# Attention's schedule in slots of four pieces in place of two, in a decoder layer on one core

## The diff under test

A slot holds four pieces of each sort (PER = 4) in place of two; LEAD goes from 9 slots to 4, and the values follow their scores one slot later (DEEP = 1), not two. The transposed shift of a full unit is made one slot ahead of its scores (C: three), after the scores of that slot and before its maxima, and VectorE copies it in the same slot, ahead of the result batches. `pt`, the exponentiated pieces, has 8 buffers in place of 6, for which `maskc` moves. The PSUM banks stay as they are.

```diff
--- before.py
+++ after.py
@@ -94,7 +94,7 @@
 class Plan:
 
 
-    LEAD, DEEP = 9, 2
+    PER, LEAD, DEEP, BUFS = 4, 4, 1, 8
 
     def __init__(self):
         self.units = []
@@ -108,13 +108,13 @@
         for n, x in enumerate(self.units):
             x.n, x.slot = n, slot
             for k in range(len(x.m)):
-                self.m_at.setdefault(slot - self.LEAD + k // 2, []).append((x, k))
-            self.tp_at.setdefault(slot - self.LEAD + (len(x.m) - 1) // 2 + 1, []).append(x)
+                self.m_at.setdefault(slot - self.LEAD + k // self.PER, []).append((x, k))
+            self.tp_at.setdefault(slot - (3 if x.kind == "C" else 1), []).append(x)
             for k, (c, *_) in enumerate(x.s):
-                self.s_at.setdefault(slot + k // 2, []).append((x, k))
+                self.s_at.setdefault(slot + k // self.PER, []).append((x, k))
                 if k + 1 == len(x.s) or x.s[k + 1][0] != c:
-                    self.out_at.setdefault(slot + k // 2 + self.DEEP + 1, []).append((x, c))
-            slot += len(x.s) // 2
+                    self.out_at.setdefault(slot + k // self.PER + self.DEEP + 1, []).append((x, c))
+            slot += (len(x.s) + self.PER - 1) // self.PER
         for f, x in enumerate(self.full):
             x.set = f % 3
         for x in self.units:
@@ -123,11 +123,11 @@
         self.end = slot + self.DEEP + 2
         use = piece = cuts = 0
         for t in range(self.first, self.end):
+            for x in self.tp_at.get(t, ()):
+                x.tp_use = use
+                use += 1
             for x, k in self.m_at.get(t, ()):
                 x.m_use = [*(x.m_use if k else []), use]
-                use += 1
-            for x in self.tp_at.get(t, ()):
-                x.tp_use = use
                 use += 1
             for x, k in self.s_at.get(t, ()):
                 x.s_no = [*(x.s_no if k else []), piece]
@@ -267,8 +267,8 @@
         tmp = at("tmp", [P, NT, HD], f32, ZB + 56 * KB)
         shr = at("shr", [8, 3, P], f32r, ZB + 58 * KB)
         identr, trimr = (at(n, [P, P], f32r, ZB + 60 * KB + 512 * k) for k, n in enumerate(("identr", "trimr")))
-        pt = at("pt", [P, 6, 512], f32, ZE)
-        maskc = at("maskc", [P, SEQ], f32r, ZE + 12 * KB)
+        pt = at("pt", [P, 8, 512], f32, ZE)
+        maskc = at("maskc", [P, SEQ], f32r, ZD + 16 * KB)
         FX = at("FX", [P, FOX_H, SEQ], f32, ZD)
         od = at("od", [P, NT, DIFF_H, HD], f32, ZE + 16 * KB)
         ot = at("ot", [P, 2, 6 * P], f32, ZE + 24 * KB)
@@ -735,7 +735,7 @@
                 if what is None:
                     return
                 c, _, _, nt = x.s[k]
-                b = x.s_no[k] % 6
+                b = x.s_no[k] % PLAN.BUFS
                 pool.wait_ge(p_ready, x.s_no[k] + 1)
                 if what[0] == "near":
                     o = pt[:, b, 0:P]
@@ -952,19 +952,19 @@
                 c, j, t0, nt = x.s[k]
                 n = x.s_no[k]
                 act.wait_ge(s_ready, n + 1)
-                if n >= 6:
-                    act.wait_ge(pv_done, n - 5)
+                if n >= PLAN.BUFS:
+                    act.wait_ge(pv_done, n - PLAN.BUFS + 1)
                 if x.kind == "C":
-                    ins = nc.scalar.activation(pt[0:HD, n % 6, :], PS[0:HD, n % 4, :], ACT.Exp,
+                    ins = nc.scalar.activation(pt[0:HD, n % PLAN.BUFS, :], PS[0:HD, n % 4, :], ACT.Exp,
                                                scale=C("slopes", x.head, x.head + 1)[0:HD],
                                                bias=C("cb", 2 * x.head + c, 2 * x.head + c + 1)[0:HD])
                 elif x.kind == "F":
-                    ins = nc.scalar.activation(pt[:, n % 6, 0:nt * P], PS[:, n % 4, 0:nt * P], ACT.Exp,
+                    ins = nc.scalar.activation(pt[:, n % PLAN.BUFS, 0:nt * P], PS[:, n % 4, 0:nt * P], ACT.Exp,
                                                bias=ncum[:, j, x.head:x.head + 1])
                 else:
                     h = x.head + (NSA_H if x.kind == "D" else 0)
                     w = 8 * h + j - 4 * c + 4
-                    ins = nc.scalar.activation(pt[:, n % 6, 0:nt * P], PS[:, n % 4, 0:nt * P], ACT.Exp,
+                    ins = nc.scalar.activation(pt[:, n % PLAN.BUFS, 0:nt * P], PS[:, n % 4, 0:nt * P], ACT.Exp,
                                                scale=C("slopes", h, h + 1), bias=C("kb", w, w + 1))
                 ins.then_inc(p_ready, 1)
 
@@ -1346,10 +1346,10 @@
                 dve.wait_ge(dq_done, i + 1)
 
             for slot_ in SLOTS:
+                for x in PLAN.tp_at.get(slot_, ()):
+                    shift_rows(x)
                 for x, c in PLAN.out_at.get(slot_, ()):
                     out_batch(x, c)
-                for x in PLAN.tp_at.get(slot_ - 1, ()):
-                    shift_rows(x)
                 for x, k in PLAN.m_at.get(slot_, ()):
                     maxima(x, k)
                     if k + 1 == len(x.m):
@@ -1766,7 +1766,7 @@
                     t = t0 + q
                     for h in range(2):
                         ins = mm(PS[h * HD:(h + 1) * HD, 6 + b % 2, (t % 4) * VW:(t % 4 + 1) * VW],
-                                 pt[0:rows, n % 6, q * P + h * HD:q * P + (h + 1) * HD],
+                                 pt[0:rows, n % PLAN.BUFS, q * P + h * HD:q * P + (h + 1) * HD],
                                  vcm[:, x.g, :] if x.kind == "C" else V[:, vh, j, :],
                                  start=first and q == 0, stop=x.kind == "C" or j == t, skip_group_check=True)
                 ins.then_inc(pv_done, 1)
@@ -1774,12 +1774,12 @@
             for slot_ in SLOTS:
                 for x, k in PLAN.s_at.get(slot_, ()):
                     scores(x, k)
+                for x in PLAN.tp_at.get(slot_, ()):
+                    shift_T(x)
                 for x, k in PLAN.m_at.get(slot_, ()):
                     max_pass(x, k)
                 for x, k in PLAN.s_at.get(slot_ - PLAN.DEEP, ()):
                     values(x, k)
-                for x in PLAN.tp_at.get(slot_, ()):
-                    shift_T(x)
 
             pe_.wait_ge(o_free, PLAN.batches)
 
```

## The computation

```python
s = jnp.einsum('bhqd,bhkd->bhqk', qb, kh) * scale + bias   # bias by head group
p = _masked_softmax(s, mask)
o = jnp.einsum('bhqk,bhkd->bhqd', p, vh)
```

## The kernel as it stood

| | |
|---|---|
| time, median of 3 | 1388.54 us (1386.72 to 1392.5) |
| profiled execution: time, span | 1391.93 us, 1390.1 us |
| busy over the span: PE, DVE, ACT, POOL | 86%, 45%, 29%, 14% |
| 480 to 560 us: PE, DVE, ACT, POOL busy | 76.51, 55.49, 40.39, 15.78 us |
| granted clock there | 0.95 |
| attention on PE | from about 370 to 785 us |
| PE waiting for the shift row's DMA (`q<-shr`), L1750, in attention | 24.6 us in 2 waits |
| PE waiting for VectorE's maxima, L1721 and L1714 | 5.2 us and 7.0 us |

### One profiled run, no edit

One profiled execution on the slowest core, in us unless ns is written; L12 is line 12 of the kernel. 1 busy time (PEld: TensorE's weight loads), 2 busy tenths in 40 slices (PEclk: granted clock), 3 DMA queues, 4 the chain that ended last, 5 costly groups with the idle time before them and its releaser, 6 DMA issues.

```text
span 1390.1 us, 22563 instructions
## 1 busy us (share of the span) xinstructions
PE 1197.7 (86%) x8298; PEld 867.8 (62%) x8298; DVE 626.0 (45%) x1567; ACT 399.4 (29%) x716; POOL 195.8 (14%) x445
## 2 busy tenths in 40 slices
PE   2899899994497999999999899937999999999840
PEld 1889788783376787788777688833444444445410
DVE  3330444322265567765677433362333333334318
ACT  5221112220254455444576322201111111111103
POOL 3020000002011112111272100001000000000014
PEclk9999999996699799999999999958999999999975
DMA  7010754327647355445321322272999999999527
GB/s 304 23 46 31 248 157 164 135 100 196 218 111 224 85 118 127 102 100 126 101 67 48 123 99 83 73 318 96 363 370 371 369 367 368 364 368 369 217 82 297
DMA packets 71482, 261.60 MB, mean 188 GB/s; under 512 B 20928, under 2 KB 29408, under 8 KB 61792
## 3 DMA queue, kind: packets, MB, share of 16 engines
q1 hardware_dynamic: 59584, 217.37, 47.3%
q0 software_dynamic: 7056, 25.69, 4.9%
q10 hardware_dynamic: 4752, 17.30, 3.1%
HBM read 206.71 MB, written 53.48 MB: 187 GB/s over the span
## 4 chain that ended last, share of the span: by engine, by line
PE 76%; DVE 9%; DMA 5%; SPq 4%; issue 3%; POOL 2%; ACT 1%; ACTq 0%; POOLq 0%; DVEq 0%
PE PS L1878 16%; PE PS L1628 11%; PE PS L1768 9%; PE PS L1893 8%; PE PS L1818 7%; PE PS L1617 5%; PE PS L1750 4%; PE PS L1721 4%; PE PS L1751 3%; PE PS L1870 2%; DMA q<-shr 2%; SPq L603 2%; PE PS L1744 1%; SPq L582 1%; DMA wst<-in_wt 1%
## 5 line engine op out<-in xcount | busy, mean ns | idle before, releaser
L1878 PE MATMUL PS<-wgu,XT 128*128 128x512 f32 x512 | 228.3, 600 | 4.0 <-DVE XT L1511 3.1
L967 ACT ACTIVATE pt<-PS,cst 128x512 f32<-128x512 f32 (+3 forms) x288 | 172.5, 650 | 199.9 <-PE PS L1751 169.3
L1274 DVE CUSTOM_DVE_ANT_0 junkm<-PS,cst 128x512 f32<-128x512 f32 (+3 forms) x288 | 143.4, 533 | 118.2 <-PE PS L1721 115.1
L1878 PEld LDWEIGHTS PS<-wgu,XT 128*128 128x128 f32 x512 | 98.5, 193 | 127.9 <-issue 125.6
L1768 PE MATMUL PS<-V,pt 128*64 128x65 f32 x3840 | 157.3, 234 | 0.0
L1768 PEld LDWEIGHTS PS<-V,pt 128*64 128x64 f32 x3840 | 133.6, 145 | 34.0 <-issue 22.5
L1721 PE MATMUL PS<-k,q 128*128 128x128 f32 (+3 forms) x336 | 97.6, 370 | 26.3 <-POOL maskc L762 15.1
L1750 PE MATMUL PS<-q,k 128*128 128x512 f32 (+1 forms) x240 | 96.0, 408 | 24.6 <-DMA q<-shr 24.6
L1893 PE MATMUL PS<-wdn,aT 128*128 128x512 f32 x256 | 115.4, 594 | 1.9 <-ACT aT L822 1.9
L742 POOL TENSOR_SCALAR_AFFINE_SELECT pt<-pt 128x128 f32<-128x128 f32 x224 | 67.6, 304 | 294.3 <-ACT pt L967 244.4
L1628 PE MATMUL PS<-hTh,wth 128*128 128x512 f32 x256 | 102.5, 401 | 4.7 <-DVE wtl L1122 4.7
(11 more groups left out here) (268 smaller groups left out, 1767.6 us busy)
## 6 DMA issues: line engine op xcount, KB each, us to landing
wgu<-in_wgu SPq DMA_DIRECT2D x33, 2048.0 KB, 11.0
wdn<-in_wdn SPq DMA_DIRECT2D x33, 1024.0 KB, 13.3
Y_d<-YO ACTq DMA_DIRECT2D x33, 512.0 KB, 11.0
q<-T_d SPq DMA_DIRECT2D x60, 256.0 KB, 4.3
k<-T_d SPq DMA_DIRECT2D x60, 256.0 KB, 5.5
wst<-in_wt SPq DMA_DIRECT2D x16, 512.0 KB, 5.9
T_d<-thi SPq DMA_DIRECT2D x16, 512.0 KB, 2.6
T_d<-tlo SPq DMA_DIRECT2D x16, 512.0 KB, 3.8
```

The source lines that it names most:

```text
L967: ins = nc.scalar.activation(pt[:, n % 6, 0:nt * P], PS[:, n % 4, 0:nt * P], ACT.Exp, scale=C("slopes", h, h + 1), bias=C("kb", w, w + 1))
L1274: V_.tensor_tensor_reduce(out=junkm[:, n % 2, 0:L], in0=PS[:, bank, 0:L], in1=tab, scale=1.0, scalar=-3e38, op0=ALU.add, op1=ALU.max, accu ...
L1878: ins = mm(PS[:, 2 + p, :], XT[:, p, c, :], wgu[q][:, c, :], start=(c == 0), stop=(c == KC - 1))
```

## Forecast, written ahead of the run

TensorE, about 95% busy in attention, was taken to set the time there. Stalls 71 us plus result batches 12, less phase changes 18 and transfers 5, add 60 us: 1448 us, range 1412 to 1485.

## Timing with the edit

The edit cost 4.7% of the run time.

The changed kernel took 1452.26 us (1451.65 to 1462.18, 4 runs), the kernel before beside it 1389.18 us: a ratio of 1.0469 (95% interval 1.0419 to 1.0519), 63 us more.

The account below looks back on a forecast made before the run.

Parts of the forecast that it names:

- The stall of a slot: Attention's maximum passes: third and fourth wait for VectorE on two banks, mean 0.85 us in 84 slots, 71 us added.
- The result batch behind the copy of the shift row: In 16 attention slots VectorE copies the shift row and writes a 1.3 us batch before the maxima: 12 us added.
- What the longer slots give back: Attention on TensorE: 84 fewer slots save 0.22 us each, 18 us; transfers get more time, perhaps 5 us of waits.
- The DMA of the shift row: Attention: longer slots give transfers more time, perhaps 5 us of waits; at best row-transfer waits mostly vanish, 15 us.
- The strongest way to a faster kernel: Attention: phase changes give 34 us, row-transfer waits 15, stalls cost only 38: 1378 us; chance 0.06 for faster by over 0.5%.

## Looking back

### Why the prediction was right, and where its terms were off

The prediction was 1448 us with a slower kernel nearly certain; 1452 us was measured, a ratio of 1.0469. Its chain held: four maximum passes in a row stall on two banks, and longer slots give back less than that. That the sum came out within 4 us is partly luck, as it left out costs and gains of about the same size.

**The main cause of the slower kernel is the four maximum passes in a row on two PSUM banks.** In the program's order the third pass waits until VectorE has read the first, and the value products stand behind the fourth, so they can't fill the gap. TensorE's waits for VectorE's maxima rose from 5.2 us to 67.7 us. When two of the four passes were moved behind the value products, and nothing else changed, the time fell from 1.0469 to 1.0061 of the kernel before (57 of 63 us). When only the maxima of the kernel before were taken in fours, it became 92 us slower (1485.68 us against 1393.01). The Trainium skill, page "PSUM — Partial Sum Buffer", section "Summary: rules for kernel authors", says that PSUM is to be read in another bank than the one a matmul writes, guarded by a semaphore for each bank. The kernel does this, and in the trace the third pass begins at 528.64, right behind VectorE's end on its bank at 528.58; no run here shows what would come of the bank being written earlier.

One run does not fit so simply. With the changed plan, but TensorE going through each slot as two scores, two maxima, two values, twice over, no four passes follow each other, and yet it took 1440.39 us (1.0364) where 1395 had been expected. Its maxima's phase is 115.3 us against 192.5 in the changed kernel, so most of the stall is gone there too; what it lost instead is put, by estimate, at 21 us of lower clock and 16 of other waits.

- **The stall of a slot**, predicted as 0.85 us in 84 slots (71 us) from a pass's start, VectorE's start 0.43 us later and its 0.69 us. The step is right: the third pass began 1.23 us after the first in a slot of the changed kernel, where about 1.2 was said. TensorE's time in the maxima's phase grew by 104.8 us (87.7 to 192.5). Less the two items that follow (20 and 18 us), some 67 us are left for this term, 0.8 us a slot, an estimate.
- **The result batch behind the copy of the shift row**, predicted as 12 us in 16 slots. With the transposed shift ahead of the scores the changed kernel was faster by 0.0145 of the time before, 20 us. Some 8 of them are a cost that was left out: the transposed shift takes one of the two banks, so that in 27 places the second pass also waited, 7.9 us in all. The other 12 are as predicted.
- **Left out: more than one batch ahead of the maxima.** In seven slots VectorE writes two result batches one after the other before it takes a maximum, and the four passes take 3.2 us; in three more its work for group C stands there, and they take 4.5 to 4.8 us. Beside the 1.83 us of a plain slot that is 18 us, which the prediction put at nothing. With two maxima moved behind the values these ten slots still wait 14.6 us, nearly all of the 14.8 us that TensorE then waits for maxima.
- **What the longer slots give back**, predicted as 18 us of phase changes and 5 us of transfers. In TensorE's timeline scores and values shrank by 44.2 us (156.8 to 128.3 and 167.1 to 151.4). To part changes of phase from waits and clock, I took for phases of the same width the duration that a quarter of them don't exceed: with it for every phase, scores and values would be 274.7 us before and 252.2 after, so 22.5 us are the phase changes, 0.27 us a slot (an estimate), where 0.22 was said. In single slots at full clock it is 8 score matmuls in 1.98 us (519.81 to 521.79) against twice 1.03, and 40 value products in 1.32 us (524.75 to 526.07) against 0.97 and 0.49 for 28 and 12. Of the other 21.7 us, 5.5 are transfers, as predicted (2.8 us for keys, 2.7 of one row's transfer, 7.3 to 4.6), and 9.2 are waits for VectorE that nobody had in the sum: 7.0 us ahead of the compressed unit's maximum pass (0 after) and 2.2 us for a shift. The last 7 us have no name; stretches of lower clock are among them.
- **The DMA of the shift row** in total did not gain: its waits are 25.0 us after, 24.6 before. The one within attention fell by 2.7 us, and the one ahead of the first score rose from 17.4 to 20.4 us, though that score began 2 us earlier (366.3 against 368.2), so this rise cost nothing.
- **The strongest way to a faster kernel**, 1378 us by stalls of only 0.45 us a slot, phase changes at 34 us and nearly all transfer waits gone, did not come: the phase changes were nearer to the 18 us of the sum. Its own sum had also left out the 12 us of the result batches, with which it gives 1390.

So 83 us of losses were predicted where the maxima's phase grew by 104.8, 22 more, and 23 us of gains where scores and values shrank by 44.2, 21 more: the two cancelled.

A theory that arose afterwards fell: that with both arrangements mended, the longer slots would show as a faster kernel. With two maxima behind the values and the transposed shift amid the scores it stood at 1.0057, not at the expected 0.995. The wait for the row's copy (6.0 us with the maxima moved alone) went down to 1.7, but the transposed shift then waited 14.7 us for VectorE to finish the shift, against 7.8. The wait of 14.6 us for maxima in the ten slots stayed as well.

### What to carry to other kernels

Count the buffers between two engines against the longest run of instructions that one engine's program fills them with, not against the mean rate: VectorE was busy 64% of attention in the kernel before (262.7 of 413 us), and four passes in a row on two banks still cost 57 us. Longer phases save 0.27 us a slot here (an estimate), so lengthen those whose buffers allow it (scores on four banks) and leave the others split. When an engine's small task, such as a copy of a row, heads its list for the slot, see what stands behind it; and look for the slots where two batches of other work fall together, since the mean slot doesn't show them.

### What the runs showed of the hardware

The idle time that a profile gives ahead of a matmul understates a stall of TensorE. With only the maxima taken in fours, 54.6 us of such waits came with a phase 95 us longer. A full-width burst had 0.80 us of idle time and was 1.04 us longer than the same passes in pairs, as a waiting pass also loses its overlap with the one before; the lower clock accounts for some 16 us more, by estimate.

TensorE's granted clock differs between orders of the same work: 0.94 of full over the attention stage in the changed kernel, 0.89 when the same plan is walked in pairs. In the latter it is at 1.2 GHz (0.50) after TensorE's wait for a shift row from 453 to 460 us, whose DMA is issued behind a large load of weights (`wraw<-in_wo`, from 442.5 us, the row at 450.6). The windows of the kernel walked in pairs, columns busy time of PE, PEld, DVE, ACT and POOL, then granted clock, DMA share and GB/s:

```profile
450.00:460.00 10.00, 2.73 (x46) 1.98 (x44) 3.46 (x15) 0.92 (x2) 0.00 (x0) 0.80 1.02 354
460.00:470.00 10.00, 9.99 (x66) 8.39 (x66) 4.61 (x19) 3.83 (x7) 1.77 (x6) 0.50 0.38 86
470.00:480.00 10.00, 9.52 (x79) 7.90 (x78) 4.63 (x14) 2.47 (x5) 1.18 (x4) 0.50 0.01 2
480.00:490.00 10.00, 9.74 (x68) 7.35 (x68) 3.71 (x16) 3.78 (x6) 0.59 (x2) 0.50 0.46 111
490.00:500.00 10.00, 9.73 (x136) 8.03 (x134) 4.96 (x22) 5.62 (x10) 2.36 (x8) 0.99 0.36 75
```

TensorE was busy almost throughout, and yet ran at half clock for 30 us, with half the matmuls in a window. The kernel before shows the same after its wait, for about 20 us. The Trainium skill, page "TensorE: Matmul & The Clock Gate", section "What's actually happening", calls the lower level the default that activity releases. The direction agrees: the clock was 1.00 before the wait of 7 us and 0.50 behind it, and it came back while TensorE was busy, after these 30 us. The slower executions of the kernel walked in pairs had the lower mean clock (1451.24 and 1446.98 us at 0.895 and 0.896, 1433.79 and 1432.73 at 0.910 and 0.905). Why one order keeps its clock longer low than another was not settled.
